# Eight instead of sixteen experts copied to bf16 per layer, and eight residual buffers in the norms

**Profiler page.** How to read it: one execution, slowest core, us unless ns; L and a number is a source line. 1 busy time by engine, 2 the same in 40 slices (tenths; PEclk the granted TensorE clock), 3 DMA queues, 4 the chain that set the end, 5 groups by cost and what they waited for, 6 DMA issues and landing times.

```text
span 4004.5 us, 60668 instructions; the slowest of 8 cores (3985.8 to 4004.5 us)
## 1 busy us (share of the span) xinstructions
PE 2573.2 (64%) x21802; PEld 1786.0 (45%) x22100; DVE 1133.1 (28%) x2094; ACT 1081.3 (27%) x2123; POOL 1021.2 (26%) x1219
## 2 busy tenths in 40 slices
PE   5954798237666666665369658963466666666653
PEld 3532354236555555554135323532355555555540
DVE  3647453321111111111235474435111111111104
ACT  4644242112111211211235452420222211112112
POOL 0032010125333333331000320101344334333300
PEclk9986898568888788877589869986788888788875
DMA  9993899999999999999699938999999999999977
GB/s 175 127 128 74 121 153 160 142 204 190 206 186 200 193 196 193 195 195 186 171 184 129 134 89 119 158 161 158 187 195 198 191 203 189 201 192 196 196 166 259
DMA packets 208546, 690.93 MB, mean 173 GB/s; under 512 B 63264, under 2 KB 116544, under 8 KB 156032
## 3 DMA queue, kind: packets, MB, share of 16 engines
q0 software_dynamic: 159632, 566.07, 83.7%
q1 hardware_dynamic: 48624, 120.95, 9.7%
HBM read 1473.40 MB, written 201.06 MB: 418 GB/s over the span
## 4 chain that ended last, share of the span: by engine, by line
PE 46%; DMA 21%; another core or an unknown queue 18%; SPq 5%; DVE 4%; issue 4%; ACT 1%; POOLq 0%; POOL 0%; DVEq 0%; ACTq 0%
PE ps_B L652 21%; PE ps_B L627 9%; DMA xt_scr<-xtb 8%; SPq L1500 4%; PE ps_B L528 3%; PE ps_Bx L385 3%; PE ps_Bx L638 2%; DMA ws<-w_gate_e 2%; DMA hB_scr<-hx 2%; DMA wga<-w_in 2%; PE ps_Bx L393 2%; DMA yt<-y_scr 2%; DMA og_scr<-stg 1%; DMA hh<-hB_scr 1%
## 5 line engine op out<-in xcount | busy, mean ns | idle before, releaser
L652 PE MATMUL ps_B<-xeT,ws 128*128 128x128 bf16 x12160 | 924.3, 246 | 531.0 <-DMA ws<-w_up_e 255.0
L652 PEld LDWEIGHTS ps_B<-xeT,ws 128*128 128x128 bf16 x12160 | 875.9, 123 | 620.5 <-issue 606.8
L1244 DVE TENSOR_TENSOR hw<-sil,ps_B 128x512 bf16<-128x512 f32 x190 | 130.7, 688 | 1490.7 <-PE ps_B L652 1490.7
L627 PE MATMUL ps_B<-ws,hw 128*128 128x512 bf16 x1332 | 389.6, 441 | 180.4 <-DMA ws<-w_down_e 155.0
L839 ACT ACTIVATE ye<-ps_B,cws 128x512 bf16<-128x512 f32 x190 | 130.5, 687 | 902.2 <-PE ps_B L627 902.2
L831 ACT ACTIVATE sil<-ps_B 128x512 f32<-128x512 f32 x190 | 113.9, 599 | 757.5 <-PE ps_B L652 757.4
L627 PEld LDWEIGHTS ps_B<-ws,hw 128*128 128x128 bf16 x1520 | 158.5, 111 | 348.3 <-issue 254.8
L1233 DVE TENSOR_SCALAR ye<-ps_B,cws 128x512 bf16<-128x512 f32 x190 | 142.7, 751 | 438.8 <-PE ps_B L627 438.8
L528 PE MATMUL ps_B<-xnT,wga 128*128 128x512 bf16 x1014 | 243.5, 394 | 35.4 <-DMA wga<-w_in 34.9
L1436 POOL DMA_INDIRECT y_scr<-ye,yix x190 | 198.8, 1046 | 246.6 <-DVE ye L1233 160.3
L1412 POOL DMA_INDIRECT xe<-xt_scr,xix x190 | 200.8, 1057 | 115.5 <-DVE xix L1213 56.2
(11 more groups left out here) (192 smaller groups left out, 3306.6 us busy)
## 6 DMA issues: line engine op xcount, KB each, us to landing
ws<-w_gate_e POOLq DMA_DIRECT2D x96, 1024.0 KB, 61.4
ws<-w_up_e POOLq DMA_DIRECT2D x96, 1024.0 KB, 63.8
ws<-w_down_e POOLq DMA_DIRECT2D x96, 1024.0 KB, 64.9
ws<-wc_scr POOLq DMA_DIRECT2D x96, 1024.0 KB, 63.6
wc_scr<-w_gate_e POOLq DMA_DIRECT2D x32, 1024.0 KB, 19.4
wc_scr<-w_up_e POOLq DMA_DIRECT2D x32, 1024.0 KB, 19.3
wc_scr<-w_down_e POOLq DMA_DIRECT2D x32, 1024.0 KB, 19.6
hA_scr<-hh SPq DMA_DIRECT2D x32, 512.0 KB, 32.1
```

The costliest lines, as they stand in the source:

```text
L627: t = e.matmul(out=bank(n + nh)[:], lhsT=hw[i % 2][:, fc * 128:(fc + 1) * 128], rhs=w[:, fc, nh * 512:(nh + 1) * 512], start=(fc == 0), st ...
L652: t = e.matmul(out=bank(n)[:, fc * 128:(fc + 1) * 128], lhsT=w[:, c, fc, :], rhs=xeT[i % 2][:, c, :], start=(c == 0), stop=(c == 7))
L1244: e.tensor_tensor(out=hw[k][:], in0=sil[k][:], in1=bank(up_bank(i) + 1)[:], op=ALU.mult).then_inc(sem("hw"), 1)
```

**Starting point.**

| | before |
|---|---|
| median of 3 runs | 3975.39 us (3968.42 to 3990.68) |
| the profiled execution's own time | 4005.52 us |
| its span (slowest core, core 2) | 4004.5 us |
| spans of the 8 cores | 3985.8 to 4004.5 us |
| busy: PE, VectorE, ScalarE, GpSimd | 2573.2, 1133.1, 1081.3, 1021.2 us |
| moved by DMA, written side | 690.93 MB, mean 173 GB/s |
| share of GpSimd's queue in 16 engines' span | 83.7% |
| chain that ended last | PE 46%, DMA 21%, another core or unknown queue 18%, SP's queue 5% |

**Reference program.**

```python
def rmsnorm(x, g):
    xf = x.astype(jnp.float32)
    r = lax.rsqrt(jnp.mean(xf * xf, axis=-1, keepdims=True) + EPS)
    return (xf * r).astype(x.dtype) * g

h = x
for l in range(DEPTH):        # DEPTH = 2
    h = h + hybrid_mixer(rmsnorm(h, norm_mix_g[l]), w_in[l], ...)
    h = h + hierarchical_moe(rmsnorm(h, norm_ffn_g[l]), w_router_group[l],
                             w_router_expert[l], w_gate_e[l], w_up_e[l], w_down_e[l])
return rmsnorm(h, norm_final_g)

# hybrid_mixer: q, k, v, u, gates = split(xn @ w_in); dilated window attention in 3 head groups,
# merged per position; multi-scale mean pooling of u; y = sigmoid(g0)*y_attn + sigmoid(g1)*y_pool;
# returns y @ w_out
# hierarchical_moe: top-1 of 8 expert groups, then top-2 of its 8 experts, rows sorted by expert:
def expert_block(args):
    xb, e = args                             # 128 rows, one of 64 experts
    h = jax.nn.silu(xb @ w_gate_e[e]) * (xb @ w_up_e[e])
    return h @ w_down_e[e]
```

**Modification.** Copies are made of every eighth expert, 24 per layer in place of 48. Each copy waits for the one before it. They are issued earlier: 4 in the first projections, 8 more up to the second, 4 in the pooling, none behind the second gate weights, and 8 with the first 8 token tiles of the gates. Three weight slots are filled at token tile 12, and 13 afterwards in place of 16. The norms have 8 residual buffers in place of 4 and 4 buffers of expert rows in place of 3, and SyncE stores a tile's residual before it issues the load of a later one. Some semaphores are merged.

```diff
-CASTX = [ex for ex in range(64) if ex % 4 == 1]
+NHX, NYT = 8, 4
+CASTX = [ex for ex in range(64) if ex % 8 == 1]
...
-    hx = [at("hx%d" % i, [128, D], F32, N0 + 4096 * i) for i in range(4)]
-    yt = [at("yt%d" % i, [128, 2, D], BF16, N0 + 16384 + 4096 * i) for i in range(3)]
+    hx = [at("hx%d" % i, [128, D], F32, (N0 if i < 4 else A0 + 76288 - 16384) + 4096 * i) for i in range(NHX)]
+    yt = [at("yt%d" % i, [128, 2, D], BF16, (N0 + 16384 if i < 3 else A0 + 24576 - 12288) + 4096 * i) for i in range(NYT)]
...
-    COPY_N, COPY_G0, COPY_G1, COPY_MIX = 6, 12, 18, 24
+    COPY_N, COPY_G1, COPY_MIX = 4, 12, 16
...
     def pool_copy(e, l, i):
-        if i >= 2:
-            e.wait_ge(sem("wc%d" % ((i - 2) % 3)), 16 * (l * len(range((i - 2) % 3, NCOPY, 3)) + (i - 2) // 3 + 1))
+        if i >= 1:
+            e.wait_ge(sem("wc"), 16 * (l * NCOPY + i))
...
         pool_wga(e, l, 1)
-        for i in range(COPY_G1 + 4, COPY_MIX):
-            pool_copy(e, l, i)
...
     def pool_gate(e, l):
...
-            n = NCOPY - COPY_MIX
-            for i in range(COPY_MIX + tt * n // NT, COPY_MIX + (tt + 1) * n // NT):
+            for i in range(min(COPY_MIX + tt, NCOPY), min(COPY_MIX + tt + 1, NCOPY)):
                 pool_copy(e, l, i)
+            if tt == 12:
+                e.wait_ge(sem("gate_g1"), (l + 1) * 32)
+                for m in range(3):
+                    pool_weight(e, l, m // 3, m % 3)
...
     def pool_assign(e, l):
...
-        for m in range(NPRE):
+        for m in range(3, NPRE):
             pool_weight(e, l, m // 3, m % 3)
...
     def sp_hx(e, n, tt):
...
-        if tt >= 4:
-            e.wait_ge(sem("ob" if n == 2 else "xnb"), tt - 3 if n == 2 else n * NT + tt - 3)
+        if tt >= NHX:
+            e.wait_ge(sem("ob" if n == 2 else "xnb"), tt - NHX + 1 if n == 2 else n * NT + tt - NHX + 1)
             if n == 1:
-                e.wait_ge(sem("hb%d" % (tt % 4)), 16 * (tt // 4))
+                e.wait_ge(sem("nst%d" % (tt % NHX)), 16 * (tt // NHX))
...
     def sp_mixer(e, l):
...
-        for tt in range(3):
+        for tt in range(NYT):
             sp_hx(e, l, tt)
         for tt in range(NT):
-            if tt + 3 < NT:
-                sp_hx(e, l, tt + 3)
             if l == 1:
                 e.wait_ge(sem("comb"), 2 * tt + 2)
-                e.dma_start(out=hB_d[tt * 128:(tt + 1) * 128, :], in_=hx[tt % 4][:]).then_inc(sem("hb%d" % (tt % 4)), 16)
+                e.dma_start(out=hB_d[tt * 128:(tt + 1) * 128, :], in_=hx[tt % NHX][:]).then_inc(sem("nst%d" % (tt % NHX)), 16)
+            if tt + NYT < NT:
+                sp_hx(e, l, tt + NYT)
```

More of the change, by code:

```diff
@@ L357, in yt_loaded @@
     def yt_loaded(n, tt):
-        return 16 * ((n - 1) * len(range(tt % 3, NT, 3)) + tt // 3 + 1)
+        return 16 * ((n - 1) * len(range(tt % NYT, NT, NYT)) + tt // NYT + 1)
     def pe_ysum(e, n, tt):
-        e.wait_ge(sem("yt%d" % (tt % 3)), yt_loaded(n, tt))
+        e.wait_ge(sem("yt%d" % (tt % NYT)), yt_loaded(n, tt))
         if tt >= 2:
@@ L367, in pe_ysum @@
             for k in range(2):
-                t = e.matmul(out=B[2 * (tt % 2) + nh][:], lhsT=identb[:], rhs=yt[tt % 3][:, k, nh * 512:(nh + 1) * 512],
+                t = e.matmul(out=B[2 * (tt % 2) + nh][:], lhsT=identb[:], rhs=yt[tt % NYT][:, k, nh * 512:(nh + 1) * 512],
                              start=(k == 0), stop=(k == 1))
@@ L493, in pe_logits @@
         if tt == 0:
-            e.wait_ge(sem("wr"), 16 * (l + 1))
+            e.wait_ge(sem("wpa"), 48 * (l + 1))
         for c in range(8):
@@ L558, in pe_gate @@
                 if n == 0:
-                    e.wait_ge(sem("wpa"), 32 * (l + 1))
+                    e.wait_ge(sem("wpa"), 48 * (l + 1))
                     e.wait_ge(sem("wpp"), 16 * (l + 1))
@@ L675, in act_square @@
         if n == 0:
-            e.wait_ge(sem("hx%d" % (tt % 4)), 16 * (tt // 4 + 1))
+            e.wait_ge(sem("hx%d" % (tt % NHX)), 16 * (tt // NHX + 1))
         else:
@@ L680, in act_square @@
             e.wait_ge(sem("ssq"), n * NT + tt - 1)
-        e.activation(out=junk[tt % 2][:], in_=hx[tt % 4][:], func=AF.Square, scale=0.03125,
+        e.activation(out=junk[tt % 2][:], in_=hx[tt % NHX][:], func=AF.Square, scale=0.03125,
                      accum_out=ssq[:, tt:tt + 1]).then_inc(sem("ssq"), 1)
@@ L746, in act_mixer @@
             act_step(e, l, st)
-        e.wait_ge(sem("pscale"), 16)
+        e.wait_ge(sem("cf"), 32)
         for gi in range(3):
@@ L868, in dve_comb @@
     def dve_comb(e, n, tt):
-        e.wait_ge(sem("hx%d" % (tt % 4)), 16 * (n * 4 + tt // 4 + 1))
+        e.wait_ge(sem("hx%d" % (tt % NHX)), 16 * (n * 2 + tt // NHX + 1))
         e.wait_ge(sem("ysum"), (n - 1) * NT + tt + 1)
         for nh in range(2):
-            hsl = hx[tt % 4][:, nh * 512:(nh + 1) * 512]
+            hsl = hx[tt % NHX][:, nh * 512:(nh + 1) * 512]
             e.tensor_tensor(out=hsl, in0=hsl, in1=B[2 * (tt % 2) + nh][:], op=ALU.add).then_inc(sem("comb"), 1)
@@ L879, in dve_norm @@
         after_step(e)
-        return e.scalar_tensor_tensor(out=out, in0=hx[tt % 4][:], scalar=rstd[:, tt:tt + 1], in1=gvA[:],
+        return e.scalar_tensor_tensor(out=out, in0=hx[tt % NHX][:], scalar=rstd[:, tt:tt + 1], in1=gvA[:],
                                       op0=ALU.mult, op1=ALU.mult)
@@ L940, in dve_merge @@
         if part == 0:
-            for g in range(2):
-                e.wait_ge(sem("mg%d_%d" % (tb % 2, g)), 16 * (l * 2 + tb // 2 + 1))
+            e.wait_ge(sem("mg%d" % (tb % 2)), 32 * (l * 2 + tb // 2 + 1))
             e.wait_ge(sem("oe"), (l * 3 + 2) * 16 + 4 * tb + 4)
@@ L1039, in dve_mixer @@
         if l == 1:
-            for k in range(4):
-                e.wait_ge(sem("hb%d" % k), 16 * 4)
+            for k in range(NHX):
+                e.wait_ge(sem("nst%d" % k), 16 * 2)
         for gi in range(3):
@@ L1249, in dve_program @@
     def dve_program(e):
-        e.wait_ge(sem("cf"), 16)
+        e.wait_ge(sem("cf"), 32)
         e.memset(eps[:], 1e-6).then_inc(sem("const"), 1)
@@ L1266, in dve_program @@
             if tt >= 2:
-                e.wait_ge(sem("ob%d" % (tt % 2)), 16 * (tt // 2))
+                e.wait_ge(sem("nst%d" % (tt % 2)), 32 + 16 * (tt // 2))
             dve_norm(e, 2, tt, ob[tt % 2][:]).then_inc(sem("ob"), 1)
     NCOPY = 3 * len(CASTX)
-    COPY_N, COPY_G0, COPY_G1, COPY_MIX = 6, 12, 18, 24
+    COPY_N, COPY_G1, COPY_MIX = 4, 12, 16
     def weight_rows(l, ex, j):
@@ L1279, in pool_copy @@
     def pool_copy(e, l, i):
-        if i >= 2:
-            e.wait_ge(sem("wc%d" % ((i - 2) % 3)), 16 * (l * len(range((i - 2) % 3, NCOPY, 3)) + (i - 2) // 3 + 1))
+        if i >= 1:
+            e.wait_ge(sem("wc"), 16 * (l * NCOPY + i))
         pieces = lambda ap: ap.rearrange("p (k n) -> (p k) n", n=1024)
-        e.dma_start(out=pieces(wc_d[i]), in_=pieces(weight_rows(l, CASTX[i // 3], i % 3))).then_inc(sem("wc%d" % (i % 3)), 16)
+        e.dma_start(out=pieces(wc_d[i]), in_=pieces(weight_rows(l, CASTX[i // 3], i % 3))).then_inc(sem("wc"), 16)
     def pool_wq(e, l, gi):
@@ L1353, in pool_mixer @@
                         in_=w_pa_d[l][128 * half:128 * half + 128, :].rearrange("(c p) n -> p c n", p=64)).then_inc(sem("wpa"), 16)
-        e.dma_start(out=wr[:], in_=wr_d[l].rearrange("(c p) n -> p c n", p=128)).then_inc(sem("wr"), 16)
+        e.dma_start(out=wr[:], in_=wr_d[l].rearrange("(c p) n -> p c n", p=128)).then_inc(sem("wpa"), 16)
         e.wait_ge(sem("pv"), (l * 3 + 2) * 16)
@@ L1422, in pool_assign @@
             e.wait_ge(sem("xt%d" % k), 16 * 8 * (l + 1))
-        for k in range(3):
-            e.wait_ge(sem("wc%d" % k), 16 * (l + 1) * len(range(k, NCOPY, 3)))
-        for m in range(NPRE):
+        e.wait_ge(sem("wc"), 16 * (l + 1) * NCOPY)
+        for m in range(3, NPRE):
             pool_weight(e, l, m // 3, m % 3)
@@ L1474, in sp_hx @@
         rows = slice(tt * 128, (tt + 1) * 128)
-        if tt >= 4:
-            e.wait_ge(sem("ob" if n == 2 else "xnb"), tt - 3 if n == 2 else n * NT + tt - 3)
+        if tt >= NHX:
+            e.wait_ge(sem("ob" if n == 2 else "xnb"), tt - NHX + 1 if n == 2 else n * NT + tt - NHX + 1)
             if n == 1:
-                e.wait_ge(sem("hb%d" % (tt % 4)), 16 * (tt // 4))
-        e.dma_start(out=hx[tt % 4][:], in_=(x_d if n == 0 else hA_d)[rows, :]).then_inc(sem("hx%d" % (tt % 4)), 16)
+                e.wait_ge(sem("nst%d" % (tt % NHX)), 16 * (tt // NHX))
+        e.dma_start(out=hx[tt % NHX][:], in_=(x_d if n == 0 else hA_d)[rows, :]).then_inc(sem("hx%d" % (tt % NHX)), 16)
         if n > 0:
-            if tt >= 3:
-                e.wait_ge(sem("ysum"), (n - 1) * NT + tt - 2)
-            e.dma_start(out=yt[tt % 3][:], in_=y2_d[tt * 256:(tt + 1) * 256, :].rearrange("(p k) n -> p k n", k=2)).then_inc(sem("yt%d" % (tt % 3)), 16)
+            if tt >= NYT:
+                e.wait_ge(sem("ysum"), (n - 1) * NT + tt - NYT + 1)
```

(19 more changed lines are left out.)

**After the run.** New time over old: 0.9643, so faster.

The changed kernel took 3835.66 us (median of five executions; 3831.72 its fastest) beside 3975.39 us before: a ratio of 0.9643, with a 95% interval of 0.9623 to 0.9663, 140 us less. Run again on another chip, the same kernel gave 0.9643 (0.9616 to 0.9671). The profiled execution took 3831.72 us with a span of 3830.6 us; the medians of the two dies are 3822 and 3823 us. Executions in which one die was slowed are left out of all ratios here.

A forecast was written before the change was run, and what follows sets the result against it. The prediction took transfers to set the pace where the experts run, elsewhere only in places. Float32 loads +120 us, savings of 87 per layer -174, norms -30: -84 us, to 3891; it predicted 3890 us, range 3815 to 3970.

The forecast's parts named there:

- The price of a float32 load: Expert stage: 24 loads per layer read float32 in place of a copy, 2.5 us more each, 120 us in all, at most 155.
- The gates' end: Last 93 us of the gates, each second tile's store waiting some 30 us beside copies: about 50 us without them, 43 saved.
- The gate weights: The 39.6 us wait for the gate weights, behind copies in the same queue: 12 us saved per layer.
- The attention stores: Stores of attention rows, 20 to 29 us each in SP's queue: fewer copies beside them, perhaps 20 us saved per layer.
- The early slots: Three weight slots filled ahead, 3 x 6 us, of which 12 us counted per layer.
- The norms: Eight buffers free the chain of residual stores: 20 us saved in the second layer's norms, 10 more in the last norm.
- The strongest way to the slower side: Float32 loads cost the full 3.2 us more, stores stay slow: savings of 110 against 155, about 4020 us; slower 0.08.

**Why the prediction was right, and where it was not.**

**The main cause.** The kernel is faster because 24 copies per layer are no longer made in stages that had no room for them, and what these copies held up cost more than the float32 loads that take their place. With the number of copies halved and nothing else changed, the stretch from first scores to gates took 267 us (before 318 and 301 us in the two layers) and the gates 298 and 293 us (before 368 and 367), the same as with the whole change. With the copies of 16 experts put back into the changed kernel, still one at a time, the ratio to the kernel before rose from 0.9643 to 0.9901. In that comparison 24 copies per layer cost 127 us of mixer and gates (5.3 us each), and 24 loads from float32 cost 69 us of the expert stage (2.9 us each). The second gain is the three slots filled early: without them the kernel took 3871.59 us, 37 us more. 102 us for the copies (0.9901 against 0.9643) and 37 us for the slots add up to the 140 us. That the two may be added is borne out by the kernel before with half its copies and nothing else changed: at 0.974 it has some 106 us of the gain, and the 38 us it lacks are about those of the slots.

**The total.** The forecast was 3890 us, 84 us less than before; measured were 3835.66 us, inside the stated range and 54 us beyond the forecast. The direction and the balance of copies against loads were right, but several terms were mis-sized, and the term for the norms was wrong. Part of the nearness is luck, as errors of opposite sign met. Between the two profiled executions mixer, gates and fill lost 287 us where 174 were forecast, the expert stages grew by 108 us where 120 were forecast, and the norms grew by 5 us where a gain of 30 was forecast. (That is 174 us in all, 34 more than the medians differ by.)

**The price of a float32 load** was put at 2.5 us more than a bf16 one, 120 us in all, at most 155. As a price it was too low: between the changed kernel and the one with 16 experts' copies in the new order the expert stages differ by 67.4 and 70.4 us, 2.9 us for each of 24 loads, 138 us in all, and with the fill, in which the first of these loads fall, by 71 and 77 us, 3.1 us each. The two traces before and after show only 108 us. Why is open: the three loads moved ahead do not explain it, since without them the expert stages were only 2 and 3 us longer. The price is about that by bytes read. In the expert stage of the first layer some 202 MB were written in each kernel, and of the 174 main loads of 1.05 MB that were issued there, 132, 153 and 174 came from float32 in the kernel before, the changed one and the one without copies; each of these reads another 1.05 MB. (The overflow blocks' loads are left out; with some 17 MB of rows beside the main loads the bytes written leave room for next to none.) Counted at the source that is, as an estimate, 324, 327 and 322 GB/s: one and the same rate within 2%, at which another 1.05 MB take 3.2 us. The Trainium skill's page HBM Reference (Specifications (TRN2)) puts a core's share, when both cores of a pair stream, at about 358 GB/s; these estimates lie 9 to 10% below it.

**The gates' end**, where tile stores stood beside copies, was to lose 43 us of 93 per layer. From the last gate matmul to the assignment it fell from 125.9 to 74.2 us and from 119.9 to 75.6 us: 52 and 44 (this cut begins earlier than that of the 93 us). The mechanism, stores slowed by copies beside them, was right: the tile store took 32.8 us before and 4.0 us after, the residual's store 32.1 and 3.6 us.

**The gate weights**, whose wait was read as 39.6 us, were to give 12 us. The 39.6 us are the time from a load's issue to its landing, and PE worked through more than half of it. Its idle time for these weights was 17.9 and 17.0 us before, and 2.5 us and nothing after: 15 and 17 us gained. The longest wait of the first layer, before and after (start, us, what, idle before it and what ended that):

```profile
453.96 5.89 PE L528 MATMUL ps_B<-xnT,wga 128*128 128x512 bf16 x16 [14.46 <-DMA wga<-w_in]
386.92 5.13 PE L531 MATMUL ps_B<-xnT,wga 128*128 128x512 bf16 x16 [2.48 <-DMA wga<-w_in]
```

The whole stretch up to the last gate matmul fell by 20 and 28 us.

**The attention stores**, which SP was slow to issue, were to give 20 us per layer. This was the term furthest off in size among the savings: scores to gates fell by 52 and 36 us. SP's issue of one store took up to 29.4 us before and at most 3.8 us after. While SP stands in it, every later store waits as well, so the stalls add up. In the first layer they made up the chain before from 195.5 to 281.6 us, 86 us, with 27 us for the last store's landing behind them.

**The early slots**, three weight loads issued at token tile 12, were counted as 12 us per layer. Taken away alone they cost 18.5 us per layer, which is the whole of three loads at about 6 us. The fill fell by 26 and 29 us, of which they are 15 and 17. For the rest the forecast had no term: the other 13 slots' loads go out at 654.9 us, 15 us ahead of the assignment, as the tile stores and the copies have landed by then; before, the first load went out at 781.65 us, when the assignment (781.1 us) had begun.

**The norms** were to give 30 us: each tile waited for its residual store in turn, and eight residual buffers were to free this chain. This step failed. From the experts' end to the second layer's scores the time went from 172.9 to 171.0 us, the last norm from 98.8 to 93.8 us, and the first norm became 11.6 us longer. The chain of residual stores was indeed broken up; 12 pieces of 6 to 12 us are gone. One round of it, before:

```profile
1988.04 6.38 DMA hB_scr<-hx
1994.49 0.32 SPq L1479
1994.91 0.38 SPq L1483
1995.38 6.09 DMA hB_scr<-hx
```

In its place stand, in the chain after:

```profile
1855.66 12.78 DMA yt<-y_scr
...
1878.76 19.67 DMA yt<-y_scr
...
1954.27 0.68 DVE hx L877
1955.13 1.30 DVE xnb L883
1956.67 0.99 PE ps_B L471 x8
1957.65 3.02 PE ps_Bx L388 x8
1960.67 0.88 PE ps_B L371 x4
1961.81 0.44 issue
1962.25 0.68 DVE hx L877
```

First the loads themselves: with more of them in flight each lands later (residual 14.6 us in place of 4.8, expert rows 16.3 in place of 6.0, medians). Then a round of sum, norm, transposes and a projection step, of 8.0 us here, against 7.0 to 7.7 us, as a rule, for a round through the store before. The DMA share of 0.76 had been read as room to be won, and what else took 7 to 8 us per tile had not been asked. In the first norm the residual loads landed in 13.8 us in place of 6.6 and the chain's piece for the first projection weights grew from 35.2 to 47.2 us. That the deeper prefetch delays those weights is an inference. There is no time for the norms' part alone. In the medians over the eight cores the three norms changed by +12, -5 and -4 us from before to after. Two kernels on one other chip, each with 24 copies per layer and differing in the norms (and in the order of the copies and the slots), show the same +12, -5 and -4 us: 3 us more in all.

**The strongest way to the slower side**, the full 3.2 us for a load with stores that stay slow, was half true: the price came near it (2.9 to 3.1 us), but the stores did not stay slow, since 24 copies fit and 48 do not. Its thought on the three early loads has something in it: two tile stores issued behind them took 20.0 and 12.2 us in the first layer, but nothing in the chain waited for them. With the last 8 copies moved beside them, three stores per layer took 23 to 34 us, and the kernel lost 44 us.

**What stays open.** How much of the 48 copies' hold-up could be avoided by another placing was not tried. Nor was one copy in flight against two in the changed kernel: that it matters little is argued from the kernel with half the copies and two in flight, which reached the same times in mixer and gates. Why the expert stages grew by 108 us and not by 138 is open as well.

**What to carry to other kernels.**

In this kernel, work moved into another stage's idle transfers was free only as long as that stage stayed bound by its engine. Past that point its price was what waited for it: the small transfers beside it in the old order, GpSimd's own queue in the new one. The first 24 copies per layer cost nothing and saved 2.8 us each, the next 24 cost 5.3 us each and saved 2.9. So vary the amount and look at PE's idle time in the stage that pays; order and placing come second, except where later work of the same queue waits for the last of what was moved: 8 copies put at the end cost 44 us. Before buffers are added to break a chain, work out the round that comes next: here it was as long as the one removed.

**What the runs showed of the hardware.**

- An issue of a plain 132 KB store on SP's queue took 0.32 us as a rule. Its longest was 29.4 us with 48 copies per layer and two in flight, 18.4 us with 24 and two in flight, 5.1 us with 48 one at a time and 3.8 us with 24 one at a time. The stores behind it wait too. Why an issue takes that long, the traces do not show.
- A copy of 1 MB (as bf16) from float32 inside DRAM landed in 19.3 us with two in flight and 48 per layer, in 10.3 us one at a time and 24 per layer: about the same amount per microsecond, so two in flight brought no more of them through.
- The 256 KB tile stores beside the copies took 32.8 us (median) with 48 per layer and two in flight, 11.0 us with 48 one at a time, 4.5 us with 24 and two in flight, 4.0 us with 24 one at a time.
- The rate of the expert stage, counted in bytes at the source, was the same (322 to 327 GB/s, an estimate from the bytes written and the loads issued) whatever the mix of float32 and bf16 loads.
